# Requesting the experts' down matrices on ScalarE's DMA queue instead of SyncE's

**Profile.** One profiled execution on the slowest core, in us unless ns is written; L12 is line 12 of the kernel. 1 busy time (PEld: TensorE's weight loads), 2 busy tenths in 40 slices (PEclk: granted clock), 3 DMA queues, 4 the chain that ended last, 5 costly groups with the idle time before them and its releaser, 6 DMA issues.

```text
span 1006.4 us, 13616 instructions
## 1 busy us (share of the span) xinstructions
PE 928.3 (92%) x5390; PEld 553.0 (55%) x5390; DVE 277.0 (28%) x732; ACT 205.6 (20%) x483; POOL 193.7 (19%) x320
## 2 busy tenths in 40 slices
PE   6899898999999999989898898799999889999886
PEld 4688686654434444434343343486677448488632
DVE  2299633410111111101100100223343145042214
ACT  2254333310000000000000000312126311012630
POOL 0077300121111111101111110211012102014313
PEclk9899999899999999999999999899999999999998
DMA  9995964679999999999999999933003842302001
GB/s 366 428 428 195 390 260 158 272 283 430 428 427 427 428 426 428 429 428 427 428 428 427 428 428 428 424 132 130 2 2 141 371 167 84 134 34 84 1 0 42
DMA packets 21949, 286.17 MB, mean 284 GB/s; under 512 B 2434, under 2 KB 3202, under 8 KB 4354
## 3 DMA queue, kind: packets, MB, share of 16 engines
q1 hardware_dynamic: 21168, 283.99, 67.8%
q10 hardware_dynamic: 722, 1.33, 0.3%
HBM read 284.26 MB, written 1.05 MB: 283 GB/s over the span
## 4 chain that ended last, share of the span: by engine, by line
PE 69%; DMA 24%; DVE 2%; POOL 2%; issue 1%; ACT 1%; SPq 1%; POOLq 0%; ACTq 0%; DVEq 0%
DMA arena<-in_w_expert_up 21%; PE bank L928 20%; PE bank L1136 14%; PE bank L1306 6%; PE bank L1153 5%; PE bank L1269 3%; PE bank L1416 3%; DMA arena<-in_w_glu 3%; PE bank L1163 3%; PE bank L1293 2%; PE bank L1124 1%; PE bank L1340 1%; PE bank L995 1%; PE bank L1283 1%; PE bank L947 1%
## 5 line engine op out<-in xcount | busy, mean ns | idle before, releaser
L1136 PE MATMUL bank<-arena 128*64 128x512 f32 x1024 | 227.4, 597 | 23.1 <-DMA arena<-in_w_expert_up 22.9
L928 PE MATMUL bank<-arena 128*128 128x256 f32 (+1 forms) x912 | 205.5, 387 | 8.9 <-ACT arena L802 4.7
L928 PEld LDWEIGHTS bank<-arena 128*128 128x128 f32 (+1 forms) x912 | 175.4, 193 | 36.7 <-issue 7.7
L1136 PEld LDWEIGHTS bank<-arena 128*64 128x64 f32 x1024 | 79.5, 138 | 167.2 <-issue 167.1
L1153 PE MATMUL bank<-arena 128*64 128x512 f32 x512 | 116.9, 599 | 0.8 <-ACT arena L772 0.8
L1715 DVE TENSOR_TENSOR arena<-bank,arena 64x512 f32<-64x512 f32 x32 | 21.8, 683 | 280.0 <-ACT arena L768 279.9
L772 ACT ACTIVATE arena<-bank 128x512 f32<-128x512 f32 x32 | 19.1, 597 | 386.8 <-PE bank L1145 386.8
L1153 PEld LDWEIGHTS bank<-arena 128*64 128x64 f32 x512 | 34.1, 136 | 65.8 <-issue 65.8
L533 POOL COPY der<-arena 128x4 f32 (+1 forms) x30 | 5.6, 187 | 319.2 <-PE bank L1145 297.5
L1163 PE MATMUL bank<-arena 64*128 64x256 f32 x512 | 65.9, 387 | 0.8 <-DVE arena L1718 0.8
L1521 DVE SCALAR_TENSOR_TENSOR bank<-arena,par,bank 128x256 f32<-128x256 f32 x152 | 61.9, 483 | 0.6
(11 more groups left out here) (238 smaller groups left out, 845.5 us busy)
## 6 DMA issues: line engine op xcount, KB each, us to landing
arena<-in_w_expert_gate SPq DMA_DIRECT2D x32, 2048.0 KB, 26.8
arena<-in_w_expert_up SPq DMA_DIRECT2D x32, 2048.0 KB, 31.2
arena<-in_w_expert_down SPq DMA_DIRECT2D x32, 2048.0 KB, 30.5
arena<-in_w_ada SPq DMA_DIRECT2D x11, 2048.0 KB, 29.2
arena<-in_w_glu SPq DMA_DIRECT2D x4, 2048.0 KB, 33.9
arena<-in_w_kv SPq DMA_DIRECT2D x4, 2048.0 KB, 19.2
arena<-in_w_in_b SPq DMA_DIRECT2D x4, 2048.0 KB, 7.8
arena<-in_w_uq SPq DMA_DIRECT2D x4, 1152.0 KB, 13.9
```

The source lines that it names most:

```text
L928: mm = pe.matmul(bank[part:part + m, at:at + n], w[:, k, lo:lo + m], rhs[:, k0 + k, :], start=(k == 0), stop=(k == tiles - 1))
L1136: mm = pe.matmul(GU_BANK[half * WIN:(half + 1) * WIN, :], xw[b][:, k, :], w[:, k, :], start=(k == 0), stop=(k == KD - 1), skip_group_check ...
```

**Timings so far.**

- median of 3 runs: 1006.28 us (1003.02 to 1006.46)
- profiled execution: its own time, its span: 1008.21 us, 1006.4 us
- PE busy: 928.3 us, 92% of the span
- ACT busy: 205.6 us, 20% of the span
- DMA: 286.17 MB, mean 284 GB/s
- chain that ended last, by engine: PE 69%, DMA 24%, all others 7%
- granted TensorE clock, mean: 0.973

**Computes.**

```python
def run_block(args):
    xb, e = args
    hid = jax.nn.silu(xb @ w_gate[e]) * (xb @ w_up[e])
    return hid @ w_down[e]

ys = lax.map(run_block, (xs, blk_expert)).reshape(n_slots, D)
out = jnp.zeros((T + 1, D), jnp.float32).at[slot_tok].add(
    ys.astype(jnp.float32) * slot_gate[:, None])[:T]
```

**Patch.** SP no longer requests the down matrices of experts 3 to 31; it goes on requesting those of experts 0 to 2 and all gate and up matrices in the same order. ScalarE requests the others in its own DMA queue, between `move_turned` and `silu` of its loop, after a wait for the same count of `y_full` as SP waited for. Slots, semaphores and what TensorE waits for are unchanged.

```diff
-            def refill(e, b, freed_gate_up, freed_down):
+            def refill(e, b, freed_gate_up):
                 sp.wait_ge(gu_full, freed_gate_up)
                 load_matrix(e + BODY, b, 0)
                 load_matrix(e + BODY, b, 1)
-                if freed_down is not None:
-                    sp.wait_ge(y_full, freed_down)
-                    load_matrix(e + (BODY - 1), (b - 1) % BODY, 2)
...
-            sp.wait_ge(y_full, EXPERTS - BODY)
-            load_matrix(EXPERTS - 1, PEELED - 1, 2)
...
             move_turned(t_full, C_T + 1, 0, t_moved)
+            def load_down(e, b, freed):
+                act.wait_ge(y_full, freed)
+                s = 3 * ((b - 1) % BODY) + 2
+                act.dma_start(whole(s), expert_w[2][bass.ds(e, 1)].rearrange("e p n -> p (e n)")) \
+                    .then_inc(sem(f"slot{s}"), 16)
             for b in range(1, BODY):
                 move_turned(t_full, C_T + b + 1, b, t_moved)
+                load_down(b + BODY - 1, b, b)
                 silu(gu_full, b + 2, silu_done)
             with act.Fori(1, LOOPS) as it:
                 for b in range(BODY):
                     move_turned(t_full, it * BODY + (C_T + b + 1), b, t_moved)
+                    load_down(it * BODY + (b + BODY - 1), b, it * BODY + b)
                     silu(gu_full, it * BODY + (b + 2), silu_done)
```

More of the change, by code:

```diff
@@ L444, in refill @@
                 load_matrix(e + BODY, b, 1)
-                if freed_down is not None:
-                    sp.wait_ge(y_full, freed_down)
-                    load_matrix(e + (BODY - 1), (b - 1) % BODY, 2)
             for b in range(BODY):
-                refill(b, b, b + 1, b or None)
+                refill(b, b, b + 1)
             with sp.Fori(1, LOOPS - 1) as it:
                 for b in range(BODY):
-                    refill(it * BODY + b, b, it * BODY + (b + 1), it * BODY + b)
+                    refill(it * BODY + b, b, it * BODY + (b + 1))
             for b in range(PEELED):
                 e = (LOOPS - 1) * BODY + b
-                refill(e, b, e + 1, e)
-            sp.wait_ge(y_full, EXPERTS - BODY)
-            load_matrix(EXPERTS - 1, PEELED - 1, 2)
+                refill(e, b, e + 1)
             with sp.If(overflow(sp)):
```

**Forecast.** The prediction took the DMA engines to bound the second half of the experts' stage, at 428 GB/s. It summed 1006.3 + 9.7 = 1016 us, with 0 for ScalarE's request, and forecast 1015.5 us, range 1005 to 1019 us.

**Outcome.** New time over old: 1.009, so slower.

The changed kernel takes 1015.25 us (median of 9 runs, 1009.29 to 1020.56), the kernel before 1006.46 us in the same comparison (1003.02 to 1008.40). The ratio is 1.009, with a 95% interval of 1.0066 to 1.0114: slower by 0.9%. The profiled execution has a span of 1013.3 us (1006.4 before).

The account below looks back on a forecast made before the run.

Parts of the forecast that it names:

- No gain from a second queue: Second half of the experts' stage: the change moves no byte and cannot raise 428 GB/s at a DMA share of 1.01.
- The order: End of the experts' stage: both last downs land early, the last up matrix at 630.4 us, costing 9.7 us.
- ScalarE's price: ScalarE's extra request ahead of `silu`: about 0.33 us, fits under 3.61 us of down matmuls, so 0.
- The sum: Whole kernel: 1006.3 + 9.7 = 1016 us, with 1015.5 us given as the forecast.

**Why the prediction was right, and which step was off.**

**The main cause.** The change makes the kernel slower, 1015.25 us against 1006.46 us (ratio 1.009, 1.0066 to 1.0114), because a second queue changes the order in which the matrices land. In the second half of the experts' stage the DMA engines are full at 428 GB/s before and after. They split evenly between two queues with work (51.6 and 49.2% of their time while a down matrix was moving). A down matrix in ScalarE's queue therefore lands some 15 us after its request where it took 35 us behind the gate and up matrices. TensorE waits for no down matrix in either kernel, and what these gain, the up matrices lose, for which TensorE does wait: 18 times instead of 15. The proof is a pair of kernels in which ScalarE asks as soon as a slot is free. With the down matrices of experts 3 to 31 in its queue the kernel took 1.0102 times the time of before; with only the last nine of them given back to SP's queue it took 0.9986 times (0.9973 to 0.9999), and its last gate and up matmuls started at 621.01 us (620.92 before the change, 632.48 with it).

**No gain from a second queue.** Said: the change moves no byte and can't raise a rate that fills the engines. Right: 428 GB/s in both. The Trainium skill, "DMA: Bandwidth & Descriptors", section "Issuing engines are not separate DMA queues", says that requests from several engines run on the same 16 DMA engines and save issue time alone; the rate agrees.

**The order.** Said: both of the last two down matrices land ahead of the last up matrix, which then ends the transfers at 630.4 us, 9.7 us late. The direction, the even split and nearly the size were right, but the account of it was off in two places. First, it took the requests to come when they came before. ScalarE asks only after it has copied the next expert's turned rows, 7.8 us later. The last down matrix was requested at 625.8 us and landed 15.2 us later, at 641.0 us, behind the last up matrix at 632.2 us. With the request moved ahead of that copy, the end of the stage came out as said: the last down at 627.3 us, the last up at 629.1 us, and 1017.13 us in all (ratio 1.0102, 1.0076 to 1.0128).

Second, the prediction put the loss at the last up matrix, and it arises long before. With all requests early, TensorE starts expert 17 at 422.31 us instead of 413.85, 8.5 us late, and the last expert, at 629.34 us, is still 8.4 us late. Putting just the last two down matrices back behind the last up matrix, with early requests, brought that one in at 618.8 us, but the kernel still took 1.0087 times the time (1.0058 to 1.0115). The experts ahead were already about 8 us late, and TensorE, at 12.99 us an expert against 14.67 us of transfers, makes up only 1.68 us for each.

**ScalarE's price.** Said: 0, because its 0.33 us request fits under the down matmuls. The request itself takes 0.34 us, and nothing waited for it: with 20 down matrices on ScalarE's queue, asked for early, the kernel is as fast as before. But its place in the program order was not free, and this is the term that was left out. The late request let the DMA engines run nearly dry around 220 us (286 instead of 338 GB/s from 200 to 240 us, 4.9 us of transfers), and this gap wasn't made good later. With the last nine down matrices given back to SP's queue but ScalarE's requests late, the last gate and up matmuls started 5.3 us later than with early requests, 626.29 against 621.01 us, and the kernel took 1.0034 times the time of before (1.0016 to 1.0052). With the down matrices of experts 3 to 31 on ScalarE's queue the lateness shows at that mark (632.48 against 629.34 us) but not in the time: 1.0090 times that of before with late requests, 1.0102 with early ones, with overlapping intervals.

**The sum.** At the mark of the last gate and up matmuls the change costs 632.48 - 620.92 = 11.6 us, where 9.7 us were forecast. The two causes don't add: alone, overtaking costs 8.4 us and lateness 5.3 us. That a down matrix asked for late also overtakes less would fit, as the last one landed behind the last up matrix, but it wasn't tried by itself. The medians differ by 8.8 us. So it is partly luck that 1015.5 us were forecast and 1015.25 measured: the sum left out the gap, and 11.6 us at the mark became 8.8 us in the time. The one profiled pair differs by 6.9 us, since the rest of the program took 353.8 us after the change and 358.4 us before, at a mean granted clock of 0.98 against 0.96. Whether the other executions of the changed kernel made up time in the same way stays open. They took 1009 to 1021 us, the slowest at the lowest mean granted clock (0.962) and the fastest at the highest (0.977); why they spread more than those of the kernel before stays open too.

**What to carry to other kernels.**

Where the DMA engines are full, a queue is an order: keep in one queue, in order of need, what the computing engine waits for. Here the second queue took half of the engines (49.2%) for matrices that nothing waited for. Before moving a request to another engine, look up what that engine waits for just ahead of it: here the request came 7.8 us later, and the gap of 4.9 us in the transfers near 220 us was still 5.3 us at the end of the stage. To read where such a loss sits, compare the start of every expert's matmuls between the kernels, and not the last one alone: with early requests, expert 17 already showed all of the 8.4 us that the last one showed.

**What the runs showed of the hardware that was not expected.**

A down matrix alone in its queue landed after 13.9 to 15.2 us in the last part of the stage, though half of 428 GB/s moves 2.1 MB in 9.8 us. About 3 us of the rest are a late start. In the changed kernel one is requested at 611.2 us, and from 612 to 615 us its queue has hardly begun:

```profile
q1 hardware_dynamic: 78, 1.21, 94.8%
q10 hardware_dynamic: 5, 0.08, 6.4%
```

With 2.10 MB of it moved from 614 to 624 us, the first 3 us or so of the 14.0 us from its request to its landing passed with little movement while the other queue kept the engines full. The down matrix requested at 508.4 us began in the same way: its queue moved nothing from 509 to 511 us. The request alone doesn't take that long: in the kernel before, SP requests one at 216.47 us, when the queue has emptied, and from 217 to 218 us it already moves:

```profile
q1 hardware_dynamic: 12, 0.20, 91.5%
```

So about 2 us of the start come only where the other queue is full. What the matrix waits for in that time wasn't tried.
